# Reordering low parts, convolutions and row loads at the end of an up projection

### What is the reference?

```python
def conv_ffn(hn, w_up, w_fconv, w_down, prefix):
    up = hn @ w_up                                   # 2048 -> 2 x 5504
    up_c, state = causal_dwconv(up, prefix, w_fconv) # 3 taps along the rows
    g, u = jnp.split(up_c, 2, axis=-1)
    return (jax.nn.silu(g) * u) @ w_down, state      # 5504 -> 2048
```

### What was edited?

- SyncE: a wait for product P_T3 of the last chunk ahead of `hidden_block(4)`; the last `keep_hidden` is issued after `down_unit(16)` instead of before `down_unit(4)`.
- GpSimd: the x rows 8 to 15 (loads n = 2, 3) are loaded back as soon as all low parts up to chunk 41 are done, the rows 0 to 7 (n = 0, 1) where all four were.
- ScalarE and VectorE, chunks 1 to 42: each split of B21, T3 and B22 is moved ahead of the convolution work that stood before it; on VectorE the low part of T4 is put ahead of `join_22`, and `gated` comes after B22's low part instead of before it. `hidden_hi(0)` and `hidden_lo(0)` go into the last chunk.
- The hand-over: `hidden_hi(4)` and `hidden_lo(4)` go ahead of `down_split(1)`, e = 5, 6 ahead of `down_split(2)` and e = 7 between 2 and 3; the convolution of chunk 42 goes into outputs j = 2 and 3 of the down projection.

```diff
@@ -683,13 +683,15 @@
             sp.wait_ge(part_lo, end + P_T4 + 1)
             down_unit(2)
             down_unit(3)
+            sp.wait_ge(product, end + P_T3 + 1)
             hidden_block(4)
             sp.wait_ge(product, end + P_T4 + 1)
             hidden_block(5)
-            keep_hidden(JF - 1)
             for d in range(RING, N_DOWN + LDN_UNITS):
                 sp.wait_ge(lo_ready, U_FFN + d - RING + 1)
                 down_unit(d)
+                if d == 4 * RING:
+                    keep_hidden(JF - 1)
                 if d == len(DOWN[0]) * KD + RING:
                     sp.wait_ge(half_used, 2 * (U_FFN + len(DOWN[0]) * KD))
                     for b in range(6, 10):
@@ -851,8 +853,10 @@
             pool.wait_ge(rstd_ready, S_FFN + 1)
             for q in range(1, JF + 1):
                 if q == JF:
-                    pool.wait_ge(product, NPROD * (JF - 1) + P_B22 + 1)
-                    for n in range(4):
+                    pool.wait_ge(part_lo, NPROD * (JF - 1))
+                    for n in (2, 3, 0, 1):
+                        if n == 0:
+                            pool.wait_ge(product, NPROD * (JF - 1) + P_B22 + 1)
                         pool.dma_start(x_t[:, 4 * n:4 * n + 4, :], x_mid[:, 4 * n:4 * n + 4, :]).then_inc(x_back[n], 16)
                 scale(q - 1, 0)
                 scale(q - 1, 1)
@@ -1271,39 +1275,42 @@
                 prefix(c)
                 part_split(n + 1)
                 snap_1(q)
+                part_split(n + 2)
                 tap_0(c, 0)
-                part_split(n + 2)
                 snap_5(q)
+                part_split(n + 3)
                 tap_0(c, 1)
-                part_split(n + 3)
                 snap_6(q)
+                part_split(n + 4)
                 silu(c)
-                part_split(n + 4)
                 keep_state(c)
+                if last:
+                    hidden_hi(0)
                 part_split(n + 5)
                 if not last:
                     part_split(n + 6)
                     part_split(n + 7)
+            hidden_hi(1)
+            hidden_hi(2)
             down_split(0)
-            hidden_hi(0)
-            hidden_hi(1)
+            hidden_hi(3)
+            hidden_hi(4)
             down_split(1)
-            hidden_hi(2)
-            hidden_hi(3)
+            hidden_hi(5)
             c = JF - 1
             take_c21(c)
+            hidden_hi(6)
             down_split(2)
-            hidden_hi(4)
-            prefix(c)
-            hidden_hi(5)
+            hidden_hi(7)
             down_split(3)
-            hidden_hi(6)
-            tap_0(c, 0)
-            hidden_hi(7)
-            tap_0(c, 1)
-            silu(c)
-            keep_state(c)
             for j in range(len(DOWN) * KD):
+                if j == 2:
+                    prefix(c)
+                    tap_0(c, 0)
+                    tap_0(c, 1)
+                if j == 3:
+                    silu(c)
+                    keep_state(c)
                 if j in (2, 3):
                     hidden_hi(2 * j + 4)
                     hidden_hi(2 * j + 5)
@@ -2425,42 +2432,43 @@
                 c, n = q - 1, NPROD * q + 1
                 last = q == JF - 1
                 part_split(n + 1)
+                part_split(n + 2)
                 convolve(c, 0, g_conv)
-                part_split(n + 2)
                 add_4(q)
+                part_split(n + 3)
                 convolve(c, 1, u_conv)
-                part_split(n + 3)
+                part_split(n + 4)
                 gated(c)
-                part_split(n + 4)
                 join_11(q)
+                if last:
+                    hidden_lo(0)
+                part_split(n + 5)
                 join_22(q)
                 if not last:
                     add_1(q + 1)
-                part_split(n + 5)
-                if not last:
                     add_3(q + 1)
                     part_split(n + 6)
                     add_2(q + 1)
                     join_12(q)
                     part_split(n + 7)
+            hidden_lo(1)
+            hidden_lo(2)
             down_split(0)
-            hidden_lo(0)
-            hidden_lo(1)
+            hidden_lo(3)
             join_12(JF - 1)
+            hidden_lo(4)
             down_split(1)
-            hidden_lo(2)
-            hidden_lo(3)
+            hidden_lo(5)
+            hidden_lo(6)
+            down_split(2)
+            hidden_lo(7)
+            down_split(3)
             c = JF - 1
-            down_split(2)
-            hidden_lo(4)
-            hidden_lo(5)
-            down_split(3)
-            hidden_lo(6)
-            convolve(c, 0, g_conv)
-            hidden_lo(7)
-            convolve(c, 1, u_conv)
-            gated(c)
             for j in range(len(DOWN) * KD):
+                if j == 2:
+                    convolve(c, 0, g_conv)
+                    convolve(c, 1, u_conv)
+                    gated(c)
                 if j in (2, 3):
                     hidden_lo(2 * j + 4)
                     hidden_lo(2 * j + 5)
```

### What did one profiled run look like?

The page is one execution under the profiler, slowest core; times in us unless marked ns, Lnnn a source line. Parts: engine busy times, 40 slices in busy tenths (PEclk is TensorE's granted clock), DMA queues, the critical chain, the costliest instruction groups (busy, mean ns, idle before and its releaser), DMA issues. The chain is left out here.

```text
span 2446.9 us, 44615 instructions
## 1 busy us (share of the span) xinstructions
PE 2378.6 (97%) x18773; PEld 2345.7 (96%) x18773; DVE 1516.8 (62%) x1855; ACT 936.5 (38%) x1491; POOL 361.6 (15%) x335
## 2 busy tenths in 40 slices
PE   8999999999999996999999999999999899999997
PEld 8999999999999985899999999999999899999997
DVE  6823645546422577788888888888888522333226
ACT  7422222223222354555554555555455311221114
POOL 0010101010111022122222222222222100000004
PEclk9999999999999998999999999999999999999999
DMA  7332424232622222533343333334443622422232
GB/s 288 103 125 78 118 81 127 78 117 84 228 87 87 87 87 108 149 112 107 108 118 118 118 107 112 106 108 116 118 118 123 256 87 89 171 87 87 88 93 92
DMA packets 88673, 285.59 MB, mean 117 GB/s; under 512 B 15672, under 2 KB 20104, under 8 KB 86432
## 3 DMA queue, kind: packets, MB, share of 16 engines
q1 hardware_dynamic: 82224, 248.12, 32.5%
q0 software_dynamic: 6112, 34.62, 3.9%
q10 hardware_dynamic: 144, 0.05, 0.0%
HBM read 257.23 MB, written 25.52 MB: 116 GB/s over the span
## 5 line engine op out<-in xcount | busy, mean ns | idle before, releaser
L1714 PE MATMUL ps_out<-parts,w_hi 128*128 128x272 f32 x2448 | 468.3, 291 | 12.7 <-ACT w_hi L1144 9.7
L1767 PE MATMUL ps_out<-d_part,w_hi 128*128 128x272 f32 x2560 | 427.9, 290 | 10.8 <-DVE d_part L2397 7.6
L1370 PE MATMUL ps_out<-a_hi,w_hi 128*128 128x272 f32 x1952 | 407.3, 290 | 0.9 <-DVE w_lo L1823 0.9
L1370 PE MATMUL ps_out<-a_lo,w_hi 128*128 128x272 f32 x1952 | 404.6, 289 | 0.0
L1370 PE MATMUL ps_out<-a_hi,w_lo 128*128 128x272 f32 x1952 | 404.6, 289 | 0.0
L1714 PEld LDWEIGHTS ps_out<-parts,w_hi 128*128 128x128 f32 x2448 | 383.9, 189 | 18.9 <-ACT w_hi L1144 9.9
L1767 PEld LDWEIGHTS ps_out<-d_part,w_hi 128*128 128x128 f32 x2560 | 362.9, 189 | 11.4 <-issue 8.0
L1714 PE MATMUL ps_out<-parts,w_lo 128*128 128x272 f32 x1224 | 354.1, 289 | 0.0
L1714 PE MATMUL ps_a<-parts,w_hi 128*128 128x272 f32 x1680 | 322.7, 292 | 3.2 <-DVE w_lo L2280 3.2
L2389 DVE TENSOR_TENSOR w_lo<-w_raw,w_hi 128x1024 fp32r<-128x1024 f32 x84 | 102.9, 1225 | 338.3 <-ACT w_hi L1239 338.3
L1370 PEld LDWEIGHTS ps_out<-a_hi,w_hi 128*128 128x128 f32 x1952 | 306.2, 188 | 5.0 <-issue 4.1
(11 more groups left out here) (428 smaller groups left out, 3600.2 us busy)
## 6 DMA issues: line engine op xcount, KB each, us to landing
w_raw<-in_wall SPq DMA_DIRECT2D x322, 512.0 KB, 4.0
raw_far<-in_wall SPq DMA_DIRECT2D x84, 512.0 KB, 4.1
hidden<-cv SPq DMA_DIRECT2D x43, 256.0 KB, 4.2
d_in<-hidden SPq DMA_DIRECT2D x10, 1088.0 KB, 8.6
x_t<-in_x SPq DMA_DIRECT2D x4, 1088.0 KB, 8.9
x_t<-in_x POOLq DMA_DIRECT2D x4, 1088.0 KB, 10.5
x_mid<-x_t POOLq DMA_DIRECT2D x2, 2176.0 KB, 6.9
x_t<-x_mid POOLq DMA_DIRECT2D x4, 1088.0 KB, 15.1
```

What stands on the lines that cost most here:

```text
L1370: ins_ = nc.tensor.matmul(out_bank(o, k)[:, 0:n[1]][:, ::-1], w, a[:, c, m:m + n[1]][:, ::-1], start=first and t == 0, stop=last and t == 2)
L1714: mm = nc.tensor.matmul(out[:, ::-1], w, t[:, a, k, :][:, ::-1], start=fresh and k == 0 and j == 0, stop=k == KH - 1 and j == 2, skip_grou ...
L1767: mm = nc.tensor.matmul(down_view(j)[:, k, :][:, ::-1], w, half(h[:, a, :], k)[:, ::-1], start=d == units[0] and b == 0 and t == 0, stop=d ...
```

### What were the times without the change?

| what | value |
|---|---|
| median of 3 runs | 2449.25 us (2446.9 to 2449.73) |
| the profiled execution | 2448.46 us, of which the profile's span is 2446.9 us |
| TensorE (PE) busy | 2378.6 us, 97% |
| VectorE (DVE) busy | 1516.8 us, 62% |
| ScalarE (ACT) busy | 936.5 us, 38% |
| GpSimd (POOL) busy | 361.6 us, 15% |
| DMA | 285.59 MB, mean 117 GB/s |

### What was expected?

TensorE, busy 97% of the span, bounds the kernel; only pauses or lower-clock matmuls can go. Seams 13.5 plus hand-over 3.0 make 16.5 us: 2448.46 to 2432.0, median 0.79 higher, said as 2433; range 2426 to 2438.

### What happened to the run time?

New time over old: 0.9922, so faster.

The changed kernel takes 2428.62 us (median of four runs, 2427.44 to 2430.8) against 2448.07 us (four runs): 19.45 us less, ratio 0.9922, 95% interval 0.9906 to 0.9937. The forecast was 2433, 16.5 us less, with a range of 2426 to 2438. The profiled execution took 2427.44 us, its span 2425.9; that is 21.0 us under the profiled one of before, of which 1.0 had arisen ahead of anything the change touches.

A forecast was written before the change was run, and what follows sets the result against it.

The forecast's parts named there:

- The seams: Chunk loop: TensorE's short waits before P_T3 (0.21 us) and P_T4 (0.12 us) in each chunk vanish, gaining 13.5 us.
- the margin of T3's low part: Last chunk: T3's low part ends at 1886.6, TensorE needs it at 1888.0, a margin of 1.4 us.
- VectorE starts at 1881.5: Last chunk: ScalarE splits B21 behind its copy of `c_gate`, taking 1.05 us, so VectorE starts then.
- The rule on shared interfaces: Chunk loop: GpSimd and VectorE contend for SBUF, so low parts moved towards the scaling risk waits; counted 0.
- the slower rival: Chunk loop: two 1.0 us collisions exceed T3's margin, TensorE waits 0.6 us per chunk; 2457 us, chance 0.03.
- the one in which a seam stays: Chunk loop: GpSimd's scaling pushes T3's low part back, leaving T4's 5.0 and the hand-over's 3.0; 2441 us, chance 0.06.
- The hand-over: From last chunk to down projection: unit 0 begins 2.9 us late, unit 1 ends at 1916.3; gain 3.0 us.
- the deduction that I made behind the sum: Hand-over: unit 1's end was taken as 1916.3 instead of 1915.4; the lower clock on unit 1 could add up to 2 us.
- The working of the DMA: Hand-over: x loads at 0.309 MB per us slow the SP queue to 0.111; block 2 lands 1903, unit 2 1910.5.
- The early x loads disturb nobody: Hand-over rival: block 2 comes before 1897, only unit 2 is late; gain 6.8 us, 2429 us, chance 0.20.
- The second pass: Down projection's second pass: its 3.1 us pause is not touched by the change.
- An edit costed at nothing: Down projection: moving the last `keep_hidden` counts 0, since TensorE had unit 4 in time before too.

The follow-up runs named there:

- e1: Kernel before with only the chunk loop's new order and its one SyncE wait, hand-over and x loads as before: 2432.74 us, ratio 0.9929.
- e5: Changed kernel with T4's low part put back behind `join_22` and `add_1` on VectorE: 2434.34 us, ratio 0.994 to the kernel before.
- e6: Changed kernel with T3's low part put back behind the up half's convolution on VectorE: 2429.44 us.
- e10: Changed kernel with VectorE's order up to T3's low part as before the change, so B21's low part is also back behind the gate's convolution: 2443.55 us.
- a0_changed: The changed kernel run again, unaltered, as yardstick for follow-up runs: 2428.43 us, ratio 0.9916 to the kernel before.
- e3: Changed kernel with all four x loads issued behind P_B22 of the last chunk, as in the kernel before: 2428.06 us.
- e4: Changed kernel with x rows 0 to 3 loaded behind the last product, all others behind unit 1 of the down projection: 2422.86 us, ratio 0.9891 to before.
- e8: e4b with hidden blocks 6 to 9 issued one by one, each ahead of every second weight unit: 2417.84 us, ratio 0.987 to the kernel before.
- e9: Kernel before with only x rows 0 to 3 loaded behind the last product, the others behind unit 1: 2454.21 us, ratio 1.0018.
- e11: e9 with, in addition, the last hidden chunk sent only behind unit 16: 2441.49 us, ratio 0.9964 to the kernel before.
- e4b: e4 run again, the changed kernel with the later x loads, as yardstick in the second series: 2422.71 us, ratio 0.9891 to the kernel before.

### Why was the prediction right, and where not?

- **The seams: right in place and size.** 13.5 forecast, 13.6 measured; a chunk of 21.05 as forecast. e1 shows that the loop's order does it and e5 that T4's seam hangs on `join_22`'s wait. What was wrong is the margin of T3's low part: 1.4 us forecast, 2.3 measured (1885.7 against 1888.0). The step that failed is "VectorE starts at 1881.5". I had let GpSimd's scaling stay where it was, but the round before had already become shorter on VectorE: `join_12` came 0.8 us earlier, the scaling with it (it started at 1861.23, 1875.9 on the old scale, against 1876.68), and so did everything behind it. I named the sums "within half a microsecond of today" and did not carry even that round the loop. e6 fell over the same step.
- **The rule on shared interfaces.** It was seen as the trace had it: the gate's scaling took 2.21 us beside low parts and the up half's 1.28. NT2's low part takes 1.41 us instead of 2.22, since ScalarE frees it only when part of the scaling is over. No collision was added, so neither the slower rival nor the one in which a seam stays came about. e10 has such a seam, but from idleness of VectorE, not from a collision.
- **The hand-over: right in kind, too small in the number I chose.** 3.0 forecast, 4.9 measured (5.1 in a0_changed). On the prediction's scale unit 0 was to begin at 1899.9 and did at 1899.3, and unit 1 to end at 1915.4 and did at 1914.5. Of the difference of 1.9 us, 0.9 is the deduction that I made behind the sum, from 1915.4 to 1916.3, for the lower clock; it fell on unit 0 and cost nothing, since the last quarter of unit 1 had to wait for e = 7 all the same. The rest is that unit 2, behind whose split e = 7 stands, landed at 1909.4 and not at 1910.5.
- **The working of the DMA was wrong in between, and its close times are in part luck.** I had the first two x loads flow from 1885.8 to 1893.0 at 0.309 MB per us with the SP queue at 0.111 beside them. They flowed from 1883.6 to about 1889 at about 0.41, and for most of that time the SP queue moved nothing, though unit 0 had been issued (tables below); from 1889 on it had its full rate. Unit 0 landed 17.0 us behind the start of P_B11, against 12.1 in e3, where no x load is ahead of it. Block 2, forecast for 1903, landed at 1902.1, but by then 15 of its 16 engines had been through for 4.1 us; in a0_changed it landed at 1898.7, and unit 1 ended at nearly the same time (1914.4 against 1914.5), since block 3 (1907.4 and 1907.2) and unit 2 (1909.4 and 1909.2) decide that.
- **"The early x loads disturb nobody" (0.20)** gives a time, 2429, that is nearer than mine to the measured 2428.6. As a mechanism it is refuted by e3 and e4: they cost 2.2 and 5.5 us at the hand-over. The total came near 2429 for other reasons. The profiled executions differ by 21.0 us where 16.5 were forecast; of the 4.5 us more, 0.1 is the loop, 1.9 the hand-over, 1.0 arose ahead of the loop and 1.4 is the clock in the second pass. The last two were not forecast and nothing ties them to the change: that part is luck.
- **The second pass.** I said that its pause is not touched. Its length was not (a step of 3.35 to 3.6 us in all profiles but e8's), but in the profile after the lower clock did not follow it, 1.4 us. In the repetition the profiled execution at 2428.2 had no lower clock there either, and that kernel's other runs lie in two groups, 2427.3 to 2428.4 and 2430.4 to 2431.3; whether this is that clock was not shown, since only one execution of each is profiled.
- **An edit costed at nothing.** For `keep_hidden` I wrote that TensorE had unit 4 in time before. In the kernel before the trace had it otherwise: output 2 waits for the addition of output 0, which stands behind unit 5's low part and ran from 1930.43 to 1931.15, while output 2 began at 1931.53, 12.0 us behind unit 2's first matmul at 1919.53.

```profile
1930.43 0.72 DVE L2481 TENSOR_TENSOR x_t<-ps_out,x_t 128x544 f32<-128x544 f32 x1
```

That is a cover of 0.4 us, which any faster hand-over uses up. e9 and e11 put its price at 12.7 us. In the sum it did no harm, as the change has the edit; a prediction of the change without it would have been far off.

### What carries over to other kernels?

An idle column does not show pauses shorter than the overlap of two matmuls. Divide the distance of two equal starts by the count of matmuls; a third of a microsecond in each of 41 rounds was worth more here than the one visible pause of 7.6 us. Put the tile for which the bounding engine waits ahead of whatever in the same queue waits for the bounding engine itself, and in the same order on both engines that make it. Large loads that are needed late belong behind the small ones that are needed now, not merely earlier: here the changed kernel issues them too early, and they are best issued after the pinch; and an engine's queue that is held by one late store holds all units behind it.

### What did the runs show of the hardware?

- Where two DMA queues both had packets to move, they moved them one for one, and the bytes went by the size of the packets. The table of queues of the changed kernel from 1884 to 1889.5, with the second two x loads against weights and small blocks:

```profile
q0 software_dynamic: 227, 1.84, 79.6%
q1 hardware_dynamic: 224, 0.48, 22.2%
```

In the earlier trace rows it is 474 packets against 478. In both the x loads' packets are of about 8 KB and those of the SP queue of 2 to 3 KB, so the x loads took 0.31 to 0.34 MB per us and the SP queue 0.09 to 0.11.
- That was not so for the first two x loads. The same table from 1870 to 1873.5:

```profile
q0 software_dynamic: 182, 1.45, 99.4%
q1 hardware_dynamic: 1, 0.00, 0.0%
```

Unit 0 was issued at 1870.03, and its packets began at 1873.5. Why the SP queue stood back there and not in the other two stretches stays open. The first packets of these x loads came 2.9 us behind their issue, where before it had been 4.2 (1866.04 to 1869.0, against 1894.78 to 1899.0).
- The same pause in the second pass was followed by the lower clock in ten of the thirteen profiles that have it and not in three (the changed kernel, a0_changed, e11). Its length does not tell them apart: steps of 3.35 to 3.59 us with the lower clock behind them, 3.40 to 3.51 without. Windows just behind it, of the changed kernel and of e4b:

```profile
2101.50:2103.50 2.00, 2.00 (x16) 2.00 (x17) 2.00 (x2) 0.92 (x1) 0.00 (x0) 1.00 0.87 233
```

```profile
2094.70:2096.70 2.00, 2.00 (x9) 2.00 (x10) 2.00 (x2) 0.91 (x1) 0.00 (x0) 0.50 0.81 223
```

16 matmuls against 9 in two microseconds, clock 1.00 against 0.50, behind pauses of 3508 and 3560 ns between two starts. TensorE had run without a gap for over 190 us ahead of it in both.
